# Order of an input projection, rotation from PSUM, and three engines for the conv taps, in a transformer trunk

### What is the reference?

```python
def attn_conv_mixer(hn, w_in, q_g, k_g, conv_w, conv_b, cln_g, cln_b, w_out, cos, sin):
    b, s, _ = hn.shape
    proj = jnp.einsum('bsd,de->bse', hn, w_in)
    q = proj[..., :Q_DIM].reshape(b, s, N_HEADS, HEAD_DIM)
    k = proj[..., Q_DIM:Q_DIM + KV_DIM].reshape(b, s, KV_HEADS, HEAD_DIM)
    v = proj[..., Q_DIM + KV_DIM:Q_DIM + 2 * KV_DIM].reshape(b, s, KV_HEADS, HEAD_DIM)
    u = proj[..., Q_DIM + 2 * KV_DIM:]
    q = apply_rope(rms_norm(q, q_g), cos, sin)
    k = apply_rope(rms_norm(k, k_g), cos, sin)
    a_out = block_attention(q, k, v)
    u = u[..., :CONV_CH] * jax.nn.sigmoid(u[..., CONV_CH:])
    u = lax.conv_general_dilated(
        u, conv_w[:, None, :], window_strides=(1,),
        padding=[(CONV_WIDTH // 2, CONV_WIDTH // 2)],
        dimension_numbers=('NWC', 'WIO', 'NWC'),
        feature_group_count=CONV_CH) + conv_b
    c_out = jax.nn.silu(layer_norm(u, cln_g, cln_b))
    mix = jnp.concatenate([a_out, c_out], axis=-1)
    return jnp.einsum('bse,ed->bsd', mix, w_out)
```

### What does the change do?

The weights of a and b are loaded in halves of 256 channels each (a chunk holds a half of a beside the same half of b), and the projection runs half of a,b / q / k,v / other half of a,b. GpSimd multiplies the gains of the q and k norms into tables of cosines and sines. VectorE rotates q from PSUM with them, unnormalized; its 1/rms goes into the scale of the exponential. k is normalized before it is rotated. Of the 124 taps, VectorE does 62 (31 of tile 0, 10 of tile 1, 21 of tile 2), GpSimd 21 of tile 1 (a product and a sum each, in an accumulator of its own), TensorE 41 (31 of tile 3, 10 of tile 2), and VectorE adds the partial results of tiles 1 and 2 at the end. All diagonal matrices are made by ScalarE, each in a place of its own. Some buffers lie elsewhere (not shown).

```diff
-    out = [("w_in", "a", 0, 4), ("w_in", "b", 0, 4), ("w_in", "col", 0, 4), ("w_in", "kv", 0, 2),
+    out = [("w_in", "ab", 0, 4), ("w_in", "q", 0, 4), ("w_in", "kv", 0, 2), ("w_in", "ab", 1, 4),
...
-EARLY = 20
-DIAGS = 6
+POOL_TAPS = tuple((1, k) for k in range(10, CONV_W))
+PE_TAPS = tuple((3, k) for k in range(CONV_W)) + tuple((2, k) for k in range(21, CONV_W))
+EARLY_TAPS = [(c, k) for k in range(10) for c in range(2)] + [(0, k) for k in range(10, 14)]
+LATE_TAPS = [x for k in range(21) for x in (((0, k + 14),) if k + 14 < CONV_W else ()) + ((2, k),)]
...
+    table = carve(T * 2 * QK).rearrange("p (t n m f) -> p t n m f", t=T, m=4, f=HALF)
+    rope = carve(T * 2 * QK).rearrange("p (m t n f) -> p m t n f", m=4, t=T, f=HALF)
+    diag = scratch[:, taken[0] - 2 * T * 2 * QK:taken[0]].rearrange("p (n c) -> p n c", c=P)
...
+            if chunk[1] == "ab":
+                dst = ring[:, slot_of(n), :].rearrange("p (k h n) -> p k h n", k=KT, h=2)
+                for half in range(2):
+                    at = 768 + half * CONV_CH + chunk[2] * 256
+                    sp.dma_start(dst[:, :, half, :], w_in[:, :, at:at + 256]).then_inc(slot_in[slot_of(n)], 16)
+                continue
...
+        hi_upto(3 + AHEAD)
+        act.wait_ge(pe_piece, 4)
+        act.activation(sig_b, G8[:, 4:6, :], ACT.Sigmoid).then_inc(sig_done, 1)
+        hi_upto(4 + AHEAD)
+        act.activation(unused[:, 0:1], eps[:, 0:1], ACT.Sqrt)
         hi_upto(7 + AHEAD)
         act.wait_ge(pe_piece, 8)
-        act.activation(sig_b, G8[:, 4:8, :], ACT.Sigmoid).then_inc(sig_done, 1)
...
+        act.activation(sq[:, :, 0:512], Y[:, 0:2, :], ACT.Square).then_inc(q_sq, 1)
+        hi_upto(8 + AHEAD)
+        act.wait_ge(pe_piece, 10)
+        act.activation(sq[:, :, 512:QK], Y[:, 2:4, 0:P], ACT.Square).then_inc(k_sq, 1)
+        act.activation(v_sb[:, :, :], Y[:, 2:4, P:2 * P], ACT.Copy).then_inc(qkv_copied, 1)
+        hi_upto(9 + AHEAD)
         act.wait_ge(qk_ss, 1)
         act.activation(s_small[:, 20:40], s_small[:, 0:20], ACT.Sqrt, bias=eps[:, 0:1], scale=1.0 / HEAD_DIM).then_inc(qk_std, 1)
-        diagonals(DIAGS + 4, EARLY)
+        act.activation(unused[:, 1:2], eps[:, 0:1], ACT.Sigmoid)
+        hi_upto(11 + AHEAD)
+
+        made = [0]
+
+        def diagonals(last):
+
+            while made[0] < min(last, len(PE_TAPS)):
+                c, k = PE_TAPS[made[0]]
+                act.activation(diag_of(made[0]), ident, ACT.Copy, scale=conv_w[:, c, k:k + 1]).then_inc(diag_a, 1)
+                made[0] += 1
+
+        act.wait_ge(qk_rot, 1)
+        diagonals(8)
         act.wait_ge(qk_tr, 1)
         act.activation(qT[:, :, :], Y[:, 0:2, :].rearrange("p b (k n) -> p (b k) n", k=2), ACT.Copy).then_inc(qk_tr_copied, 1)
         act.activation(kT[:, :, :], Y[:, 2, :].rearrange("p (k n) -> p k n", k=2), ACT.Copy).then_inc(qk_tr_copied, 1)
+        act.wait_ge(pe_piece, 14)
+        act.wait_ge(glu_done, 1)
+        act.activation(sig_b, G8[:, 6:8, :], ACT.Sigmoid).then_inc(sig_done, 1)
+        hi_upto(13 + AHEAD)
+        diagonals(12)
...
-                                   bias=s_small[:, 44 + 2 * (i % 2) + t:45 + 2 * (i % 2) + t], scale=HEAD_DIM ** -0.5,
+                                   bias=s_small[:, 44 + 2 * (i % 2) + t:45 + 2 * (i % 2) + t],
+                                   scale=qk_scale[:, t * 10 + i:t * 10 + i + 1],
...
+            diagonals(12 + 4 * (i + 1))
...
-        lo_upto(7 + AHEAD)
-        dve.wait_ge(pads_set, 1)
-        dve.wait_ge(sig_done, 1)
-        dve.tensor_tensor(upad[:, :, PAD:PAD + SEQ], G8[:, 0:4, :], sig_b, ALU.mult).then_inc(glu_done, 1)
-        dve.wait_ge(glu_done, 1)
-
-
-        taps = [(k, c) for k in range(CONV_W) for c in range(2)]
-
-        def tap(n):
-            k, c = taps[n]
+        lo_upto(3 + AHEAD)
+
+        def glu(half):
+            c = slice(2 * half, 2 * half + 2)
+            dve.wait_ge(sig_done, half + 1)
+            dve.tensor_tensor(upad[:, c, PAD:PAD + SEQ], G8[:, c, :], sig_b, ALU.mult).then_inc(glu_done, 1)
+            dve.wait_ge(glu_done, half + 1)
+
+        def tap(c, k):
             if k == 0:
                 dve.tensor_scalar(conv[:, c, :], upad[:, c, 0:SEQ], conv_w[:, c, 0:1], conv_b[:, c:c + 1],
-                                  ALU.mult, ALU.add).then_inc(conv_v, 1)
+                                  ALU.mult, ALU.add).then_inc(conv_v[c], 1)
             else:
-                dve.wait_ge(conv_v, n - 1)
+                dve.wait_ge(conv_v[c], k)
                 dve.scalar_tensor_tensor(out=conv[:, c, :], in0=upad[:, c, k:k + SEQ], scalar=conv_w[:, c, k:k + 1],
-                                         in1=conv[:, c, :], op0=ALU.mult, op1=ALU.add).then_inc(conv_v, 1)
-
-        nt = 0
-        for n in range(8, 14):
-            for _ in range(5):
-                tap(nt)
-                nt += 1
+                                         in1=conv[:, c, :], op0=ALU.mult, op1=ALU.add).then_inc(conv_v[c], 1)
+
+        early, late = list(EARLY_TAPS), list(LATE_TAPS)
+
+        def taps(todo, n):
+            for c, k in todo[:n]:
+                tap(c, k)
+            del todo[:n]
+
+        dve.wait_ge(pads_set, 1)
+        glu(0)
+        for n in range(4, 8):
+            taps(early, 4)
             lo_upto(n + AHEAD)
-        dve.wait_ge(qkv_copied, 2)
-        qkh = qk.rearrange("p t (n f) -> p (t n) f", f=HEAD_DIM)
-        link(dve.tensor_tensor(sq, qk, qk, ALU.mult))
-        dve.tensor_reduce(s_small[:, 0:20], sq.rearrange("p t (n f) -> p (t n) f", f=HEAD_DIM), AX.X, ALU.add).then_inc(qk_ss, 1)
+        taps(early, 2)
+
+        def rope_of(src, heads, first):
+            for m, c in ((0, 0), (1, 1), (2, 1), (3, 0)):
+                ins = dve.tensor_tensor(rope[:, m, :, first:first + heads, :], src[:, :, :, c, :],
+                                        table[:, :, first:first + heads, m, :], ALU.mult)
+            link(ins)
+
+        def rotated(dst, heads, first, c):
+            m, op = ((0, ALU.subtract), (2, ALU.add))[c]
+            return dve.tensor_tensor(dst, rope[:, m, :, first:first + heads, :], rope[:, m + 1, :, first:first + heads, :], op)
+
+        dve.wait_ge(q_sq, 1)
+        dve.wait_ge(table_set, 8)
+        rope_of(Y[:, 0:2, :].rearrange("p t (n c f) -> p t n c f", c=2, f=HALF), HEADS, 0)
+        q_out = rot[:, :, 0:512].rearrange("p t (n c f) -> p t n c f", c=2, f=HALF)
+        for c in range(2):
+            rotated(q_out[:, :, :, c, :], HEADS, 0, c)
+        ss_t = s_small[:, 0:20].rearrange("p (t n) -> p t n", t=T)
+        for t in range(T):
+            dve.tensor_reduce(ss_t[:, t, 0:HEADS], sq[:, t, 0:512].rearrange("p (n f) -> p n f", f=HEAD_DIM), AX.X, ALU.add)
+        lo_upto(8 + AHEAD)
+        dve.wait_ge(k_sq, 1)
+        for t in range(T):
+            ins = dve.tensor_reduce(ss_t[:, t, HEADS:], sq[:, t, 512:QK].rearrange("p (n f) -> p n f", f=HEAD_DIM), AX.X, ALU.add)
+        ins.then_inc(qk_ss, 1)
+        lo_upto(9 + AHEAD)
         dve.wait_ge(qk_std, 1)
         link(dve.reciprocal(s_small[:, 0:20], s_small[:, 20:40]))
-        link(dve.tensor_tensor(qkh, qkh, s_small[:, 0:20].unsqueeze(2).broadcast_to([P, 20, HEAD_DIM]), ALU.mult))
-        for t in range(T):
-            ins = dve.tensor_tensor(qk[:, t, :], qk[:, t, :], qk_gain, ALU.mult)
+        for t in range(T):
+            ins = dve.tensor_tensor(k_n[:, t, :].rearrange("p (n f) -> p n f", f=HEAD_DIM),
+                                    Y[:, 2 + t, 0:P].rearrange("p (n f) -> p n f", f=HEAD_DIM),
+                                    ss_t[:, t, HEADS:].unsqueeze(2).broadcast_to([P, KV_HEADS, HEAD_DIM]), ALU.mult)
         link(ins)
...
+        dve.tensor_scalar(qk_scale[:, 0:20], s_small[:, 0:20], HEAD_DIM ** -0.5, None, ALU.mult)
+        dve.tensor_scalar(qk_scale[:, 20:40], s_small[:, 0:20], -HEAD_DIM ** -0.5, None, ALU.mult)
+        rope_of(k_n.rearrange("p t (n c f) -> p t n c f", c=2, f=HALF), KV_HEADS, HEADS)
+        k_out = rot[:, :, 512:768].rearrange("p t (n u c f) -> p t n u c f", u=2, c=2, f=HALF)
+        for c in range(2):
+            for u in range(2):
+                ins = rotated(k_out[:, :, :, u, c, :], KV_HEADS, HEADS, c)
         ins.then_inc(qk_rot, 1)
+        taps(early, len(early))
+        lo_upto(11 + AHEAD)
+        glu(1)
+        nqk = qk_scale[:, 20:40].rearrange("p (t n) -> p n t", t=T)
         for i in range(HEADS + 2):
             if i < HEADS:
                 b = i % 2
                 dve.wait_ge(sc_done, i + 1)
                 link(dve.tensor_reduce(s_small[:, 40 + 2 * b:42 + 2 * b], Y[:, b, :].rearrange("p (t n) -> p t n", t=T), AX.X, ALU.max))
-                dve.tensor_scalar(s_small[:, 44 + 2 * b:46 + 2 * b], s_small[:, 40 + 2 * b:42 + 2 * b], -HEAD_DIM ** -0.5,
-                                  None, ALU.mult).then_inc(neg_done, 1)
-            for _ in range(4):
-                if nt < len(taps):
-                    tap(nt)
-                    nt += 1
```

(157 more changed lines are left out.)

### What did one profiled run look like?

The page is one execution under the profiler, slowest core; times in us unless marked ns, Lnnn a source line. Parts: engine busy times, 40 slices in busy tenths (PEclk is TensorE's granted clock), DMA queues, the critical chain, the costliest instruction groups (busy, mean ns, idle before and its releaser), DMA issues. The chain is left out here.

```text
span 1452.0 us, 20181 instructions
## 1 busy us (share of the span) xinstructions
PE 1406.4 (97%) x7030; PEld 1177.8 (81%) x7030; DVE 1179.5 (81%) x1326; ACT 1025.0 (71%) x1223; POOL 29.2 (2%) x40
## 2 busy tenths in 40 slices
PE   5999999999799999999999999999999999999998
PEld 5866999998588888887888888788888878878876
DVE  3776655556679989989998998999899899989985
ACT  4545644445668878878887887888788788788864
POOL 1230000000000000000000000000000000000000
PEclk9999999999889999999999999999999999999999
DMA  8501963367359799979979998997998999799920
GB/s 313 175 0 49 391 212 117 116 213 262 120 191 384 277 391 379 373 289 384 373 283 393 378 356 306 383 375 281 389 374 319 351 375 376 288 386 372 334 92 29
DMA packets 172426, 415.61 MB, mean 286 GB/s; under 512 B 3424, under 2 KB 8160, under 8 KB 172256
## 3 DMA queue, kind: packets, MB, share of 16 engines
q1 hardware_dynamic: 171088, 412.10, 77.0%
q10 hardware_dynamic: 1296, 2.95, 0.6%
HBM read 413.99 MB, written 1.05 MB: 286 GB/s over the span
## 5 line engine op out<-in xcount | busy, mean ns | idle before, releaser
L638 DVE TENSOR_TENSOR lo_ring<-ring,hi_ring 128x1024 fp32r<-128x1024 f32 x782 | 942.8, 1224 | 199.7 <-ACT hi_ring L386 157.9
L386 ACT ACTIVATE hi_ring<-ring 128x1024 fp32r<-128x1024 f32 x782 | 826.4, 1062 | 324.2 <-PE G L1055 193.2
L1053 PE MATMUL G<-hi_ring,xT_hi 128*128 128x512 f32 x896 | 356.8, 398 | 0.0
L1055 PE MATMUL G<-lo_ring,xT_hi 128*128 128x512 f32 x896 | 349.5, 390 | 0.0
L1054 PE MATMUL G<-hi_ring,xT_lo 128*128 128x512 f32 x896 | 348.9, 389 | 0.0
L1053 PE MATMUL Y<-hi_ring,mT_hi 128*128 128x512 f32 x568 | 223.8, 394 | 0.0
L1055 PE MATMUL Y<-lo_ring,mT_hi 128*128 128x512 f32 x568 | 221.3, 390 | 0.0
L1054 PE MATMUL Y<-hi_ring,mT_lo 128*128 128x512 f32 x568 | 221.2, 389 | 0.0
L1055 PEld LDWEIGHTS G<-lo_ring,xT_hi 128*128 128x128 f32 x896 | 168.2, 188 | 35.9
L1053 PEld LDWEIGHTS G<-hi_ring,xT_hi 128*128 128x128 f32 x896 | 168.3, 188 | 35.5 <-issue 1.9
L1054 PEld LDWEIGHTS G<-hi_ring,xT_lo 128*128 128x128 f32 x896 | 168.4, 188 | 35.2 <-issue 1.9
(11 more groups left out here) (193 smaller groups left out, 1013.1 us busy)
## 6 DMA issues: line engine op xcount, KB each, us to landing
ring<-in_moe_wg SPq DMA_DIRECT2D x56, 2048.0 KB, 9.4
ring<-in_moe_wu SPq DMA_DIRECT2D x56, 2048.0 KB, 9.8
ring<-in_moe_wd SPq DMA_DIRECT2D x56, 2048.0 KB, 9.6
ring<-in_ffn_wg SPq DMA_DIRECT2D x5, 2048.0 KB, 7.9
ring<-in_ffn_wu SPq DMA_DIRECT2D x5, 2048.0 KB, 10.1
ring<-in_ffn_wd SPq DMA_DIRECT2D x5, 2048.0 KB, 8.7
ring<-in_w_in SPq DMA_DIRECT2D x3, 2048.0 KB, 18.1
ring<-in_ple_gate_w SPq DMA_DIRECT2D x3, 2048.0 KB, 9.0
```

Source lines behind the costliest of these rows:

```text
L386: act.activation(hi_ring[:, n % AHEAD, :], where, ACT.Copy).then_inc(hi_done, 1)
L638: dve.tensor_tensor(lo_ring[:, n % AHEAD, :], where, hi_ring[:, n % AHEAD, :].bitcast(F32), ALU.subtract).then_inc(lo_done, 1)
L1053: pe.matmul(dst, s_hi, m_hi, start=start, stop=False, skip_group_check=True)
L1055: return pe.matmul(dst, s_hi, m_lo, start=False, stop=stop, skip_group_check=True)
```

### How long did it take before?

| quantity | us |
|---|---|
| median of 3 runs | 1451.63 |
| span of the profiled execution | 1452.0 |
| busy PE / DVE / ACT / POOL | 1406.4 / 1179.5 / 1025.0 / 29.2 |
| starts of two splits in a row on ScalarE | 37.33, 40.20 |
| first piece of q on TensorE | 45.77 |
| k copied out of PSUM (start, duration) | 63.59, 0.36 |
| last of the rotations on VectorE (start, duration) | 82.19, 0.35 |
| copies of transposed q and k on ScalarE (duration) | 1.02 and 0.59 |
| last matmuls of the head loop end | 120.56 |

### What was predicted before the run?

The attention chain, not TensorE's load alone, was taken as the path: scores 18 to 19 us earlier, head loop 41 instead of 35, additions 0.9, means 12 earlier, 2 taken off for GpSimd; 1442 us, range 1435 to 1448.5.

### What happened to the run time?

The kernel needs nearly the same time, 0.22% less.

The changed kernel takes 1447.89 us (median of 16 runs, 1447.21 to 1449.56), the kernel before 1451.32 us on the same chips (16 runs, 1448.66 to 1453.35). The ratio is 0.9978, with a 95% interval from 0.9971 to 0.9985: 3.4 us faster, where about 10 were forecast. The profiled execution has a span of 1446.0 us against 1452.0. That is more than the medians differ by: spans of the 25 runs of the kernel before that were made beside the experiments were 1447.5 to 1452.1, so its traced execution is one of the longer ones.

The account below looks back on a forecast made before the run.

Parts of the forecast that it names:

- VectorE takes four taps in 1.8 us and a split in 1.23 a piece, so the scores start at 67.: VectorE ahead of the scores: four taps 1.8 us, one split 1.23 a piece; scores start 18 to 19 us earlier.
- GpSimd could be late; 1.3 to 1.9 us an operation, two microseconds allowed for it.: GpSimd's 21 products and 20 sums of 256 elements end between 91 and 115; 2 us taken off for that.
- The head loop takes 41 us instead of 35.: Head loop: TensorE carries four taps in every head, 4.4 us a head, so some 41 us instead of 35.
- Means 12 us earlier, the stages behind shift as they are.: Channel means start near 110 instead of 121.85, 12 us earlier; the stages behind them shift unchanged.
- The strongest way to slower, GpSimd over 2.05 us an operation,: GpSimd's operations: above 2.05 us each, slower; at 2.5 means start at 140, kernel 1470 us; chance of slower 0.07.

### Why was the prediction wrong?

**The main cause of the measured outcome is that GpSimd's taps slow VectorE down while they run, ahead of the scores, where VectorE's work is the path.** With the same taps done by VectorE instead and nothing left out, the kernel took 1440.73 us against 1448.66 on the same chip: 7.9 us, more than the whole gain of 3.4 that the change brings. With 19 of GpSimd's 21 taps left out of the kernel it took 1439.89 us (the kernel before took 1452.33 beside it). The rest of the change is worth 11.3 us (1440.73 against 1452.05), and the GpSimd part takes most of that away again.

The two traces on that chip, the second of the changed kernel and the one with the taps on VectorE, account for it. The first gating (the product that makes the first half of the gated unit, just ahead of GpSimd's taps) starts at 37.10 and 37.13, the first scores at 72.18 and 65.74: 6.4 us are lost ahead of the scores, on VectorE. From the scores to the means it takes 44.8 and 42.8 us: the first head is 3.2 us slower at a lower granted clock, and the other has 1.2 us of extra taps to set against that. The means come 8.4 us apart.

Point by point:

- *VectorE takes four taps in 1.8 us and a split in 1.23 a piece, so the scores start at 67.* This is the step that failed. The splits were right (1.21), four taps took 2.5 to 2.9, the six behind the rotation 3.76 instead of 2.83, and the rotation of k 3.29 instead of 1.80. The prediction took VectorE's times from a trace in which GpSimd had no such work, and put what GpSimd does to them at nothing. The scores started at 73.09 in one trace of the changed kernel and at 72.18 in another. With 19 of GpSimd's 21 taps left out they started at 66.47, so the rest of that sum (order of pieces, rotation from PSUM, transposes, copies, gating) was sized well.
- *GpSimd could be late; 1.3 to 1.9 us an operation, two microseconds allowed for it.* The danger was seen on the wrong side. GpSimd took 1.10 us an operation, was through at 84.0, some 30 us before it was needed, and no engine waited for it. The trace of before did hold a hint in VectorE's taps (L700): while GpSimd made diagonal matrices, from 63 us on, five of them took 2.14 and 2.23 us, and 2.07 just before.

```profile
59.94 2.07 DVE L700 SCALAR_TENSOR_TENSOR ring<-ring,vec 128x256 f32<-128x256 f32 x5
...
63.05 2.14 DVE L700 SCALAR_TENSOR_TENSOR ring<-ring,vec 128x256 f32<-128x256 f32 x5
...
66.24 2.23 DVE L700 SCALAR_TENSOR_TENSOR ring<-ring,vec 128x256 f32<-128x256 f32 x5
```

  Products of 128 elements added 0.07 to 0.16 us to five taps there; products and sums of 256 elements in an unbroken row, from 39 to 84 us, added 0.84 to 1.19 to four. The sign was there, its size was not.
- *The head loop takes 41 us instead of 35.* Right: from the first scores to the last values it took 41.4 (73.09 to 114.51), with heads of 4.43 in its middle. Of that 1.7 were the slow first taps; with 19 of GpSimd's taps left out, the way from the scores to the means took 41.6 instead of 43.2. But the 35 us held such a slow start too: in the kernel before, the first eight taps (L1147) took 3.23 us instead of 2.00 and the scores behind them 1.53 instead of 1.13, at a granted clock of 0.87 from 80 to 90 us:

```profile
86.79 3.23 PE L1147 MATMUL G<-ring 128*128 128x256 f32 x8
```

  So of the slow start, 1.7 us in one trace of the changed kernel and 3.2 in the other, some 1.6 us stand in the kernel before as well.
- *Means 12 us earlier, the stages behind shift as they are.* The means came 5.6 us earlier in the trace, at 116.30, and 6.0 were left at the end: nothing was lost behind. From the means to the end all traces took the same, 1329.6 to 1330.2 us. With the taps back on VectorE the means came at 108.54, 13.3 earlier. Without the 2 us allowed for GpSimd the forecast would have been 1440, and that is near what the kernel takes without the interference (1439.9 and 1440.7). That the two agree to a microsecond is in part luck: the means came 13.3 and 13.8 us earlier there, not 12, and by the medians 11.3 and 12.4 were left of it.
- *The strongest way to slower, GpSimd over 2.05 us an operation,* did not occur.

Which VectorE instructions are stretched follows a pattern: taps and the rotation of k, with two inputs in SBUF, are (four products of 128 elements took 1.66 us against 0.90); the products of the rotation of q, with one input in PSUM, are not (0.676 us each with GpSimd, 0.682 without); reductions are not (1.26 and 1.27). The scaling of the probabilities, one SBUF input and a scalar, is (1.08 against 0.62). GpSimd is held up in turn: most products took 0.92 to 1.10 us, but those beside a split up to 2.15, and there the split of 1024 elements kept its 1.21 or took 1.4 at most. The Trainium skill, "SBUF — State Buffer", section "Who interferes with whom", states that a VectorE instruction with two SBUF inputs contends with a GpSimd instruction that reads SBUF, that `tensor_scalar` can do so too where it uses both ports, and that reductions never do on this chip. The durations here agree with each of these. The Trainium skill, "SBUF — State Buffer", section "Who interferes with whom", also has the order of issue decide: the one that comes second waits for the whole of the first. Start times do not show that order here: the product of 2.14 us is recorded from 44.18 us, the split beside it, which took its 1.21, from 44.41, and until 44.48 a tap was still running.

What stays open: whether TensorE's lower clock at the start of the head loop (1.7 us in one trace, 3.2 in the other) comes from its waits, since no run changed only them, and from 20 to 30 us, behind a wait of 7.1 us, the granted clock was 1.00 in one trace and 0.78 in another, at the same work; how much is lost by loading weights in narrow strips of 256 columns (with strips of 512 the first split came 0.5 to 1.1 us earlier, and the kernel took 1447.42 us, which the medians do not tell apart); why the first gating began 0.9 us later in the first trace of the changed kernel than in its second; and why the traced execution of the kernel before is some 2 us longer than its median.

### What carries over to other kernels?

Before work is handed to an idle GpSimd, look at what VectorE does at that time: if it has two inputs in SBUF and lies on the path, GpSimd's help can cost more than it brings. Here 21 taps are about 21 x 0.41 = 8.6 us of VectorE's time, for which the head loop had room: done there, they made it 1.2 us longer. On GpSimd they held VectorE up by 6.4 us ahead of the scores, where VectorE's work is the path, and the kernel took 7.9 us more. Moved into the head loop, GpSimd's taps still cost half of that, so count what room is left there too. Instructions that read PSUM and reductions were not stretched; to put such work beside them is a guess from this, which no run tried. When a second engine is asked to help, forecast both durations, its own and that of the engine it helps.

### What did the runs show that was not expected?

VectorE's slowdown is large for such small instructions: 0.63 to 0.72 us a tap instead of 0.42, while GpSimd has work. GpSimd's own times move less: by the median 1.09 us a product and 0.74 a sum of 256 elements, against 0.92 and 0.73 where VectorE stood idle or made a reduction (72.9 to 74.7 us). The cost shows in two places: 6.4 us from the first gating to the first scores (35.1 against 28.6 with the taps on VectorE), and 1.7 and 3.2 us at the start of the head loop, where TensorE, which had waited, ran at a lower granted clock (0.83 and 0.66 of 2.4 GHz, as means from 70 to 80 us in its two traces, 1.00 with the taps on VectorE). That the waits are the reason for the second is likely, and not shown.
